# Moving the FFN's pre-norm and transpose from a stage of its own into the attention epilogue

**Profile.** One profiled execution on the slowest core, in us unless ns is written; L12 is line 12 of the kernel. 1 busy time (PEld: TensorE's weight loads), 2 busy tenths in 40 slices (PEclk: granted clock), 3 DMA queues, 4 the chain that ended last, 5 costly groups with the idle time before them and its releaser, 6 DMA issues.

```text
span 12828.0 us, 195818 instructions; the slowest of 8 cores (12772.4 to 12828.0 us)
## 1 busy us (share of the span) xinstructions
PE 10852.6 (85%) x70720; PEld 5364.5 (42%) x70720; DVE 4798.0 (37%) x8838; ACT 4109.2 (32%) x9109; POOL 310.0 (2%) x513
## 2 busy tenths in 40 slices
PE   3289888978979888897898888989889898789898
PEld 2044444434435444444444443444434444444443
DVE  1035215424521542542263263136326314236214
ACT  1042143234224323313432332343243133243142
POOL 2100000000000000000000000000000000000000
PEclk8589978988987899897798988879889888889979
DMA  9821222222231232223213213221221332321233
GB/s 137 91 76 50 97 66 70 84 85 71 71 95 53 64 109 68 65 83 88 63 49 114 68 60 111 62 75 49 100 80 49 112 73 85 97 80 51 98 77 99
DMA packets 522071, 1018.18 MB, mean 79 GB/s; under 512 B 165444, under 2 KB 231108, under 8 KB 520648
## 3 DMA queue, kind: packets, MB, share of 16 engines
q1 hardware_dynamic: 337448, 887.39, 21.1%
q0 software_dynamic: 183680, 118.26, 7.9%
HBM read 934.97 MB, written 238.55 MB: 91 GB/s over the span
## 4 chain that ended last, share of the span: by engine, by line
PE 71%; DVE 9%; issue 8%; DMA 6%; ACT 4%; POOL 1%; another core or an unknown queue 1%; DVEq 0%; SPq 0%; ACTq 0%; POOLq 0%
PE ps_all L885 10%; PE ps_all L877 10%; PE ps_all L950 9%; PE ps_all L522 8%; PE ps_all L682 7%; PE ps_all L774 6%; PE ps_all L673 5%; PE ps_all L940 4%; PE ps_all L709 3%; PE ps_all L539 3%; DVE cv_u L897 2%; DVE cv_u L900 2%; ACT sg_u L904 2%; PE ps_all L677 1%; PE ps_all L761 1%
## 5 line engine op out<-in xcount | busy, mean ns | idle before, releaser
L687 ACT ACTIVATE PT_u<-ps_all 128x512 bf16<-128x512 f32 (+3 forms) x3072 | 1338.9, 465 | 1829.2 <-PE ps_all L682 1803.9
L877 PE MATMUL ps_all<-h2T_u,wg_u 128*128 128x512 bf16 x7744 | 1849.9, 381 | 19.7 <-DVE h2T_u L843 19.7
L885 PE MATMUL ps_all<-h2T_u,wu_u 128*128 128x512 bf16 x7744 | 1840.5, 380 | 4.0 <-DVE aT_u L907 3.7
L904 ACT ACTIVATE sg_u<-cv_u,convp_sb_u 128x512 f32<-128x512 f32 x968 | 699.0, 722 | 2430.0 <-DVE cv_u L900 2429.9
L380 PE MATMUL ps_all<-ident_u,hb_u 128*128 128x128 bf16 (+1 forms) x3264 | 404.7, 302 | 1012.1 <-DVE ss_u L361 587.0
L950 PE MATMUL ps_all<-wd_u,aT_u 128*128 128x512 bf16 x5632 | 1217.5, 379 | 0.0
L877 PEld LDWEIGHTS ps_all<-h2T_u,wg_u 128*128 128x128 bf16 x7744 | 754.5, 98 | 953.4 <-issue 42.6
L682 PE MATMUL ps_all<-QT_u,KT_u 64*128 64x128 bf16 x8496 | 1103.2, 238 | 0.0
L522 PE MATMUL ps_all<-hT_u,wst_u 128*128 128x512 bf16 (+1 forms) x5184 | 1100.4, 375 | 0.0
L907 DVE TENSOR_TENSOR aT_u<-sg_u,ps_all 128x512 bf16<-128x512 f32 x968 | 665.1, 687 | 978.5 <-ACT sg_u L904 779.1
L885 PEld LDWEIGHTS ps_all<-h2T_u,wu_u 128*128 128x128 bf16 x7744 | 685.8, 97 | 738.7 <-issue 13.3
(11 more groups left out here) (99 smaller groups left out, 10260.2 us busy)
## 6 DMA issues: line engine op xcount, KB each, us to landing
xm_d<-p2x_u SPq DMA_DIRECT2D x184, 512.0 KB, 2.6
p3x_u<-xm_d SPq DMA_DIRECT2D x176, 512.0 KB, 4.4
p4x_u<-xm_d SPq DMA_DIRECT2D x176, 512.0 KB, 4.1
wg_u<-ws_g SPq DMA_DIRECT2D x264, 256.0 KB, 2.6
wu_u<-ws_u SPq DMA_DIRECT2D x264, 256.0 KB, 2.6
wd_u<-wm_d SPq DMA_DIRECT2D x132, 512.0 KB, 10.2
x_d<-p4x_u SPq DMA_DIRECT2D x96, 512.0 KB, 2.7
p1x_u<-x_d SPq DMA_DIRECT2D x96, 512.0 KB, 4.3
```

The costliest lines, as they stand in the source:

```text
L687: T.op("act", lambda e, S=S, i0=i0, cnt=cnt, pi=pi: e.activation(out=PT[pi][:, i0 * 128:(i0 + cnt) * 128], in_=S[:, 0:cnt * 128], func=AF. ...
L877: T.op("pe", lambda e, ci=ci, pg=pg, c=c, c0=c0, n128=n128: e.matmul(pg[:, 0:n128], lhsT=wg[c % 3][:, ci, :], rhs=h2T[:, ci, c0:c0 + n128] ...
L885: T.op("pe", lambda e, ci=ci, pu=pu, c=c, c0=c0, n128=n128: e.matmul(pu[:, 0:n128], lhsT=wu[c % 3][:, ci, :], rhs=h2T[:, ci, c0 + 1:c0 + 1 ...
L904: T.op("act", lambda e, sgb=sgb, cvb=cvb, cw=cw, n128=n128: e.activation(out=sgb[:, 0:n128], in_=cvb[:, 0:n128], func=AF.Silu, bias=cw[:, ...
```

**Starting point.**

- time, median of 4 runs: 13754.37 us (13156.84 to 13916.14)
- time of the profiled execution: 12829.48 us
- its span, slowest core: 12828.0 us (cores 12772.4 to 12828.0)
- granted TensorE clock, mean of a core: 0.870 to 0.873 of full speed
- PE / DVE / ACT busy: 85% / 37% / 32% of the span
- chain that ended last: PE 71%, DVE 9%, issue 8%, DMA 6%, ACT 4%
- q1, the transfers of SyncE: 337448 packets, 887.39 MB

**Reference program.**

```python
def rms_norm(x, g):
    xf = x.astype(jnp.float32)
    y = xf * lax.rsqrt(jnp.mean(xf * xf, axis=-1, keepdims=True) + EPS)
    return (y * g.astype(jnp.float32)).astype(x.dtype)
...
def conv_ffn(h, w_gate, w_up, conv_w, conv_b, w_down):
    T = h.shape[1]
    g = h @ w_gate
    pad = CONV_W // 2
    gp = jnp.pad(g, ((0, 0), (pad, pad), (0, 0)))
    g = sum(gp[:, tap:tap + T] * conv_w[tap] for tap in range(CONV_W)) + conv_b
    return (jax.nn.silu(g) * (h @ w_up)) @ w_down
...
    for i in range(DEPTH):                      # trunk: layer 0 windowed, layer 1 neighbourhood attention
        h = rms_norm(x, g_mix[i])
...
        x = x + jnp.concatenate([o_mix, o_mem], axis=-1) @ w_o[i]
        h = rms_norm(x, g_ffn[i])
        x = x + conv_ffn(h, w_gate[i], w_up[i], conv_w[i], conv_b[i], w_down[i])
    return rms_norm(x, g_final)
```

**Patch.**

`h2T` is allocated for the whole layer pass. A tile's epilogue gets the FFN's norm behind its residual add (Square, Sqrt and, on alternate tiles, the scaled copy on ScalarE; the rest on VectorE) and two further pieces that transpose the normed tile through PSUM bank 4 and write it to `h2T`; tiles next to the FFN's range give only its halo column. The pieces of the epilogue are issued behind the scores of tasks 1, 3, 5, 8, 12 and 14 instead of 1, 3, 6 and 10. The FFN's own norm stage, with its loads of `xm_d`, goes; the store to `xm_d` and the later load for the down projection's residual stay.

```diff
@@ -425,6 +425,14 @@
         KH = 4 if l == 0 else 12
         KCH = 4 if l == 0 else 6
         win = ws_in[l]
+        nff = ffb - ffa
+        ntk = nff * 128
+        lay = ExitStack()
+        h2T = sb("h2T", [128, 8, ntk + 2], BF16, lay)
+        R_h2 = [T.res("h2T%d" % i) for i in range(nff)]
+        R_h2h = T.res("h2Th")
+        T.op("dve", lambda e: e.memset(h2T[:, :, 0:1], 0.0), writes=[R_h2h])
+        T.op("dve", lambda e: e.memset(h2T[:, :, ntk + 1:ntk + 2], 0.0), writes=[R_h2h])
         with ExitStack() as att:
             QT = sb("QT", [128, 8, ntok], BF16, att)
             KT = sb("KT", [128, KCH, ntok], BF16, att)
@@ -582,6 +590,11 @@
                 den = [sb("den%d" % i, [128, 32], F32, p2) for i in range(2)]
                 R_den = [T.res("den%d" % i) for i in range(2)]
                 LAG = 3 if l == 0 else 1
+                n2junk = sb("n2junk", [128, D], BF16, p2)
+                n2ss = [sb("n2ss%d" % i_, [128, 4], F32, p2) for i_ in range(2)]
+                n2hb = [sb("n2hb%d" % i_, [128, D], BF16, p2) for i_ in range(2)]
+                R_n2 = [T.res("n2_%d" % i_) for i_ in range(2)]
+                R_n2hb = [T.res("n2hb%d" % i_) for i_ in range(2)]
                 sbk = [0]
                 ps4bf = ps_all[:, 2048:2560].bitcast(BF16)
                 pend_epi = [None]
@@ -781,7 +794,55 @@
                         def e3():
                             ehalf(1)
                             T.dma("sp", xm_d[t * 128:(t + 1) * 128, :], xsb[xi][:], R_xsb[xi], reads=[R_xsb[xi]], writes=[R_xm])
-                        return [lambda: e1(0), lambda: e1(1), lambda: ehalf(0), e3]
+                        need = (ffa - 1 <= t <= ffb)
+
+                        def e_norm():
+                            if not need:
+                                return
+                            ss, hb, Rn, Rhb = n2ss[i], n2hb[i], R_n2[i], R_n2hb[i]
+                            xs_ap = xsb[xi][:]
+                            T.op("act", lambda e: e.activation(out=n2junk[:], in_=xs_ap, func=AF.Square, accum_out=ss[:, 0:1]),
+                                 reads=[R_xsb[xi]], writes=[Rn])
+                            T.op("dve", lambda e: e.tensor_scalar(out=ss[:, 1:2], in0=ss[:, 0:1], scalar1=1.0 / D, scalar2=EPS,
+                                                                  op0=ALU.mult, op1=ALU.add), reads=[Rn], writes=[Rn])
+                            T.op("act", lambda e: e.activation(out=ss[:, 2:3], in_=ss[:, 1:2], func=AF.Sqrt), reads=[Rn], writes=[Rn])
+                            T.op("dve", lambda e: e.reciprocal(out=ss[:, 3:4], in_=ss[:, 2:3]), reads=[Rn], writes=[Rn])
+                            if i == 0:
+                                T.op("act", lambda e: e.activation(out=hb[:], in_=xs_ap, func=AF.Copy, scale=ss[:, 3:4]),
+                                     reads=[R_xsb[xi], Rn], writes=[Rhb])
+                            else:
+                                T.op("dve", lambda e: e.tensor_scalar(out=hb[:], in0=xs_ap, scalar1=ss[:, 3:4], scalar2=None, op0=ALU.mult),
+                                     reads=[R_xsb[xi], Rn], writes=[Rhb])
+
+                        def e_t(part):
+                            if not need:
+                                return
+                            hb, Rhb = n2hb[i], R_n2hb[i]
+                            pa, Rp = bank(4)
+                            for c in range(4 * part, 4 * part + 4):
+                                T.op("pe", lambda e, c=c: e.matmul(pa[:, (c % 4) * 128:(c % 4 + 1) * 128], lhsT=hb[:, c * 128:(c + 1) * 128],
+                                                                   rhs=ident[:], start=True, stop=True),
+                                     reads=[Rhb, R_const], writes=[Rp])
+                            src = pa[:, 0:512].rearrange("p (c n) -> p c n", c=4)
+                            goff = GFFN[l] + 4 * part
+                            if ffa <= t < ffb:
+                                k_ = t - ffa
+                                dst = h2T[:, 4 * part:4 * part + 4, 1 + k_ * 128:1 + (k_ + 1) * 128]
+                                gb = gcols[:, goff:goff + 4].unsqueeze(2).broadcast_to([128, 4, 128])
+                                T.op("dve", lambda e: e.tensor_tensor(out=dst, in0=src, in1=gb, op=ALU.mult),
+                                     reads=[Rp, R_cl], writes=[R_h2[k_]])
+                            else:
+                                col = 127 if t == ffa - 1 else 0
+                                dcol = 0 if t == ffa - 1 else ntk + 1
+                                dst = h2T[:, 4 * part:4 * part + 4, dcol:dcol + 1]
+                                gb = gcols[:, goff:goff + 4].unsqueeze(2)
+                                T.op("dve", lambda e: e.tensor_tensor(out=dst, in0=src[:, :, col:col + 1], in1=gb, op=ALU.mult),
+                                     reads=[Rp, R_cl], writes=[R_h2h])
+
+                        def e3n():
+                            e3()
+                            e_norm()
+                        return [lambda: e1(0), lambda: e1(1), lambda: ehalf(0), e3n, lambda: e_t(0), lambda: e_t(1)]
 
                     prev = pend_epi[0]
                     for k, tk in enumerate(tasks):
@@ -792,10 +853,14 @@
                                 prev[0]()
                             elif k == 3:
                                 prev[1]()
-                            elif k == 6:
+                            elif k == 5:
                                 prev[2]()
-                            elif k == 10:
+                            elif k == 8:
                                 prev[3]()
+                            elif k == 12:
+                                prev[4]()
+                            elif k == 14:
+                                prev[5]()
                         if k >= LAG:
                             doB(tasks[k - LAG])
                     for k in range(max(0, len(tasks) - LAG), len(tasks)):
@@ -805,42 +870,10 @@
                     for f_ in pend_epi[0]:
                         f_()
             T.barrier()
-        nff = ffb - ffa
-        ntk = nff * 128
         with ExitStack() as p3:
             aT = sb("aT", [128, NFC, ntk], BF16, p3)
             R_aT = T.res("aT")
             with ExitStack() as p3a:
-                h2T = sb("h2T", [128, 8, ntk + 2], BF16, p3a)
-                R_h2 = [T.res("h2T%d" % i) for i in range(nff)]
-                R_h2h = T.res("h2Th")
-                NB3 = 4
-                xsb = [sb("p3x%d" % i, [128, D], F32, p3a) for i in range(NB3)]
-                R_xsb = [T.res("p3x%d" % i) for i in range(NB3)]
-                nbs = []
-                for i in range(NB3):
-                    nbs.append((sb("junk%d" % i, [128, D], BF16, p3a), sb("ss%d" % i, [128, 4], F32, p3a), T.res("nrm%d" % i),
-                                sb("hb%d" % i, [128, D], BF16, p3a), T.res("hb%d" % i)))
-                hh = sb("hh", [128, 8, 2], BF16, p3a)
-                R_hh = T.res("hh")
-                tb = ffa * 128 - 1
-                ta = ffb * 128
-
-                def halo_pre(xb, Rxb):
-                    T.op("dve", lambda e: e.memset(xb[0:2, :], 0.0), writes=[Rxb])
-                    if ata * 128 <= tb:
-                        T.dma("sp", xb[0:1, :], xm_d[tb:tb + 1, :], Rxb, reads=[R_xm], writes=[Rxb])
-                    if ta < atb * 128:
-                        T.dma("sp", xb[1:2, :], xm_d[ta:ta + 1, :], Rxb, reads=[R_xm], writes=[Rxb])
-
-                items = [dict(src=None, pre=halo_pre, np=2, goff=GFFN[l], dst=hh[:, :, :], Rdst=R_hh)]
-                for k in range(nff):
-                    t = ffa + k
-                    items.append(dict(src=xm_d[t * 128:(t + 1) * 128, :], rsrc=[R_xm], np=128, goff=GFFN[l],
-                                      dst=h2T[:, :, 1 + k * 128:1 + (k + 1) * 128], Rdst=R_h2[k]))
-                norm_pipeline(items, xsb, R_xsb, nbs, [2, 3])
-                T.op("dve", lambda e: e.tensor_copy(out=h2T[:, :, 0:1], in_=hh[:, :, 0:1]), reads=[R_hh], writes=[R_h2h])
-                T.op("dve", lambda e: e.tensor_copy(out=h2T[:, :, ntk + 1:ntk + 2], in_=hh[:, :, 1:2]), reads=[R_hh], writes=[R_h2h])
                 wg = [sb("wg%d" % i, [128, 8, 128], BF16, p3a) for i in range(3)]
                 wu = [sb("wu%d" % i, [128, 8, 128], BF16, p3a) for i in range(3)]
                 R_wg = [T.res("wg%d" % i) for i in range(3)]
@@ -966,6 +999,7 @@
                             T.dma("sp", seg["y_out"][(t - oa) * 128:(t - oa + 1) * 128, :], ysb[j][:], R_y[j],
                                   reads=[R_y[j]], writes=[seg["R_y"]])
             T.barrier()
+        lay.close()
 
     segs = []
     for s in range(4):
```

**After the run.** Slower: a run takes 6.8% more time than it did.

The changed kernel took 14356.17 us, median of 7 runs (13722.88 to 14983.58), the kernel before 13754.37 us, median of 10 (12819.08 to 14127.88). Both medians contain executions in which the cores of one die or of both ran at a lower clock, so the comparison goes by undisturbed executions and dies, and of the two profiles that have no undisturbed die (the one with transposes that need not wait and the one without the norm) attention alone is read. So compared, the ratio is 1.0678, 95% interval 1.0615 to 1.0742.

What follows compares the result with a forecast made beforehand. The prediction took TensorE to bound the kernel and summed -390 (gap) + 630 (stalls) + 200 (clock) = +440 us, 3.2%, on 13754 us. It predicted 14200 us, range 13600 to 14750, with 0.66 for slower by over 2%.

Steps and rivals of the forecast that it cites:

- gap between attention and FFN, less the last tile's norm that stays: Between attention and FFN: removing the norm stage saves about 550 us, less about 13 us per layer, net about 390 us.
- TensorE standing still in attention: Attention loop: TensorE waits 3 to 4 us a tile for the held Exp, 180 x 3.5 = 630 us slower.
- attention's other matmuls taking longer: Attention loop: stalls of that length pull TensorE's clock down for part of each tile, 200 us slower.
- the 13 us assumed: Layer end: last tile's norm, barrier and first weight load stay or become exposed, about 13 us for each of 12 layers.
- Exp is held for 7 to 8 us: ScalarE in each tile's epilogue: next Exp waits for output projection, add, Square, Sqrt, any copy and two table loads, 7 to 8 us.

**Why the direction was right and the size was not.**

The change made the kernel slower because it put the norm's ScalarE work, with a switch of activation tables and back, between the Exps that feed TensorE. With the norm's instructions left out of the epilogue, attention took 3930 to 4029 us; with them 5299 us; before 3822 us. The forecast said slower by 440 us; it was 893 us in the profiles. That the measured median of 14356 us lies near the forecast 14200 us is luck: the two medians differ by 602 us, the kernels compared alike by 893 us. Term by term, the forecast against TensorE's times in the two profiles:

| term | forecast | profiles |
|---|---|---|
| gap between attention and FFN, less the last tile's norm that stays | -390 | -586 + 74 = -512 |
| TensorE standing still in attention | +630 | 899 - 244 - 63 = +592 |
| the transposes, now inside attention | not listed | 212 - 12 = +200 |
| attention's other matmuls taking longer | +200 | 822 - 212 = +610 |

(Standing still is attention's length less TensorE's busy time, 899 us after and 244 before; busy time grew by 822 us. The last tile's norm, at the end of ten passes, is 74 us in all, 63 us of it standing still and 12 us transposes.)

- That the gap goes was right, and its size was put too low: the twelve gaps were 642 us, not about 550. What stays, 7.4 us of the last tile's norm in ten passes and 56/12 = 4.7 us for the barrier and the first weights in each, was near the 13 us assumed.
- That Exp is held for 7 to 8 us from the output projection's second half, and that TensorE stands still 3 to 4 us a tile, was near: a tile in layer 1 without the copy on ScalarE showed 7.2 us and 4.03 us, one in layer 0 with the copy 8.7 us and 2.66 + 1.31 us (the forecast's own terms add up to 7.0 and 8.2 us), and 592 us in all were measured for 630. Where TensorE waits does not matter: with transposes that need not wait for the norm, the die's time stayed within 10 us.
- The step that failed is the clock: the forecast had it lower "for part of each tile", at 200 us. Attention's old matmuls took 610 us longer while the FFN's kept their 381 ns. The granted clock has two levels here, 2.4 and 1.2 GHz, and its mean fell from 0.92 to 0.70 in layer 0 and from 0.76 to 0.64 in layer 1. After a stall of 2.66 and 1.31 us a 128x384 matmul took 0.51 us instead of 0.32. The level accounts for it: of these 28576 matmuls 7119 started at 1.2 GHz before and 18000 after, and at the kernel before's own times for each level that alone is 622 us (it and the 610 us count overlapping matmuls differently). In layer 0 the clock fell one to three times in a stage before and 16 times after. With 18 useless matmuls issued in each tile where TensorE waits, the clock rose to 0.85 and 0.73 and a die took 13330 us instead of 13700, although TensorE did more. How much standing still it takes is open: two table loads a tile alone, in the kernel before, added 64 us of it, and the matmuls took 270 us longer.
- The Trainium skill, "TensorE: Matmul & The Clock Gate", section "HAM oscillation", tells of waits between bursts of matmuls (there for DMA) that put the clock back to its lower level, tile after tile. In layer 0 this trace agrees, with waits for ScalarE: 16 falls in a stage. In layer 1 it falls so without long waits too: 14 or 15 times in a stage of 16 tiles in the kernel before, with TensorE busy 362.85 of 380.95 us.
- The second, smaller slip: the transposes were counted as gone with the gap, but they came back in attention, 200 us.
- More than half of what the norm costs in attention (1270 to 1369 us) goes with the table switch, and its price is not its length. Taken out of the changed kernel it gave back 748 us where the 350 loads that went are 449 us; put alone into the kernel before it cost 330 us, where its 344 loads are 441 us. Behind a Square nothing of it is hidden (in the tiles shown, the wait of the values fell from 4.03 to 1.32 us for two loads of 1.28 us), and it pulls the clock down with it. What the Square and the copy cost by themselves, no run shows. The Trainium skill, "ScalarE: Activation LUTs", section "Table sets: the hidden batching unit", counts two loads for an Exp followed by a Sqrt, as seen here (180 for Sqrt where the separate stage had 12, and 182 for Exp in place of 12).

**What to carry to other kernels.**

Before moving a norm into a loop that lives on Exp, count how long the in-order engine holds the next Exp, table loads included, against the matmuls already in hand; what exceeds it is paid in every tile. Then price the clock too: here the loop's matmuls, slower with waits of a few microseconds in each tile, cost 610 us where the waits cost 592 us. A separate stage of 50 us a pass with one table load was cheaper than the same work in 16 tiles with two loads each.

**What the hardware showed that was not expected.**

- Useless matmuls in a stall made the kernel 370 us faster per die (13700 to 13330 us).
- A switch of tables shows no cost beyond its load: Exp starts 0.02 us after the load's end (1909.48 + 1.28 to 1910.78), and two switches fewer shortened the hold by 2.70 us for 2.57 us of loads.
- Layer 1's attention runs at a clock of 0.76 in the kernel before, falling once in nearly every tile, with TensorE busy 362.85 of 380.95 us; no run here tells why.
